# Storing sixteen cast weight chunks at their second use instead of their first

### Which function is being tuned?

```python
h = rms_norm(x, norm_g)
z = jnp.einsum("btd,de->bte", h, w_in) + b_in           # one projection, 13 column ranges
mq, mk, mv, mo, mz, mi, mf, aq, ak, av, az, gm, ga = jnp.split(z, points, axis=-1)
h_m = mlstm_branch(mq, mk, mv, mo, mi, mf, ...)          # causal conv + SiLU on q, k; chunkwise memory
h_a = band_attention_prompt(q, k, v, rel_bias)           # own 64-chunk and 8 before it
u_m = jnp.einsum("btc,cd->btd", h_m * jax.nn.silu(mz), w_bm)
u_a = jnp.einsum("btc,cd->btd", h_a * jax.nn.silu(az), w_ba)
mix = jax.nn.sigmoid(gm) * u_m + jax.nn.sigmoid(ga) * u_a
y = x + jnp.einsum("btd,de->bte", mix, w_out)
```

### Which lines change?

Before, `first` is the load number at which a chunk is cast and stored, and a later load is a reload. Now `stored` takes its place: for the pieces mo, mz, aq and mv it is the second load of the chunk, for all others still the first. Every load up to and including it is a cast by GpSimd's queue, the store follows only that one, and the reloads come after it. For the sixteen chunks tile 0 has a cast and no store, tile 1 a cast and a store, and tiles 2 to 7 reloads as before. So there are 84 casts in place of 68, 460 reloads in place of 476, and 68 stores as before.

```diff
+STORED_LATE = ("mo", "mz", "aq", "mv",)
...
-def with_stores(order, LN, loads, first):
+def with_stores(order, LN, loads, stored):
...
-            if first[loads[q]] == q and q not in seen:
+            if stored[loads[q]] == q and q not in seen:
...
-    first = {}
+    stored, seen = {}, set()
     for k, piece in enumerate(loads):
-        first.setdefault(piece, k)
+        if piece in seen or PIECES[piece[0]] not in STORED_LATE:
+            stored.setdefault(piece, k)
+        seen.add(piece)
...
-            return f"{'c' if FIRST[LOADS[q]] == q else 'l'}_c{PLACE[q]}", q
+            return f"{'c' if q <= STORED[LOADS[q]] else 'l'}_c{PLACE[q]}", q
...
                 if kind == "wl":
                     q = s[1]
-                    if FIRST[LOADS[q]] == q:
+                    if q <= STORED[LOADS[q]]:
                         if NEED[q] is not None:
                             W.wait_ge(*at("p_acc", LAST_USE[NEED[q]]))
-                            if FIRST[LOADS[NEED[q]]] == NEED[q]:
+                            if STORED[LOADS[NEED[q]]] == NEED[q]:
                                 W.wait_ge(*at(f"s_w{PLACE[NEED[q]]}", NEED[q]))
                         g, c = LOADS[q]
                         pool.dma_start(out=chunk(q), in_=w_all[4 * g + c]).then_inc(*tick(*arrival(q), 16))
...
-                    q0, x, (g, c) = FIRST[LOADS[q]], NEED[q], LOADS[q]
-                    if q0 != q:
+                    q0, x, (g, c) = STORED[LOADS[q]], NEED[q], LOADS[q]
+                    if q > q0:
                         W.wait_ge(*at(f"s_w{PLACE[q0]}", q0))
                         W.wait_ge(*at("p_acc", LAST_USE[x]))
-                        if FIRST[LOADS[x]] == x:
+                        if STORED[LOADS[x]] == x:
                             W.wait_ge(*at(f"s_w{PLACE[x]}", x))
                         sp.dma_start(out=chunk(q), in_=wscr[4 * g + c]).then_inc(*tick(*arrival(q), 16))
```

More of the change, by code:

```diff
@@ L358, in plan @@
             place.append(w)
-    first = {}
+    stored, seen = {}, set()
     for k, piece in enumerate(loads):
-        first.setdefault(piece, k)
-    out = with_stores(out, LN, loads, first)
-    return out, banks_of(out), LN, loads, place, need, last_use, first
-ORDER, BANK, LOADNO, LOADS, PLACE, NEED, LAST_USE, FIRST = plan()
+        if piece in seen or PIECES[piece[0]] not in STORED_LATE:
+            stored.setdefault(piece, k)
+        seen.add(piece)
+    out = with_stores(out, LN, loads, stored)
+    return out, banks_of(out), LN, loads, place, need, last_use, stored
+ORDER, BANK, LOADNO, LOADS, PLACE, NEED, LAST_USE, STORED = plan()
 def numbered(test):
```

### Where does the old version spend its time?

How to read it: one execution, slowest core, us unless ns; L and a number is a source line. 1 busy time by engine, 2 the same in 40 slices (tenths; PEclk the granted TensorE clock), 3 DMA queues, 4 the chain that set the end, 5 groups by cost and what they waited for, 6 DMA issues and landing times.

```text
span 1324.1 us, 29640 instructions; the slowest of 8 cores (1319.1 to 1324.1 us)
## 1 busy us (share of the span) xinstructions
PE 1243.5 (94%) x8782; PEld 647.9 (49%) x8782; DVE 840.8 (63%) x1565; ACT 806.2 (61%) x1642; POOL 337.5 (25%) x524
## 2 busy tenths in 40 slices
PE   2948989989999999999999999999999999999996
PEld 1423455445544555445554455445544555445552
DVE  4377475744787468864687568764787468864533
ACT  2756757655656666675766555765766666776420
POOL 5313241244321232222221132123221232131321
PEclk9969989999999999999999999999999999999998
DMA  9988683498763556466463656446563646565471
GB/s 194 236 150 180 145 140 91 103 180 239 198 211 115 185 153 193 141 206 203 134 214 106 204 162 198 162 131 189 151 201 116 187 136 196 164 196 183 150 222 63
DMA packets 125673, 222.69 MB, mean 168 GB/s; under 512 B 22396, under 2 KB 24208, under 8 KB 125264
## 3 DMA queue, kind: packets, MB, share of 16 engines
q1 hardware_dynamic: 104384, 197.18, 48.6%
q0 software_dynamic: 20384, 22.36, 11.4%
q10 hardware_dynamic: 752, 1.27, 0.4%
HBM read 200.79 MB, written 40.17 MB: 182 GB/s over the span
## 4 chain that ended last, share of the span: by engine, by line
PE 84%; DVE 5%; issue 5%; ACT 3%; POOL 2%; DVEq 0%; ACTq 0%; POOLq 0%
PE ps_B L721 43%; PE ps_B L733 8%; PE ps_B L905 8%; PE ps_B L893 8%; PE ps_B L818 5%; PE ps_B L834 2%; DVE sb_CA L1281 2%; PE ps_B L734 2%; PE ps_B L705 1%; PE ps_B L744 1%; PE ps_B L712 1%; POOL sb_mixT L1602 1%; PE ps_B L782 1%; PE ps_B L754 1%; PE ps_B L797 1%
## 5 line engine op out<-in xcount | busy, mean ns | idle before, releaser
L721 PE MATMUL ps_B<-sb_hT,sb_ring 128*128 128x512 bf16 x2816 | 676.1, 385 | 12.9 <-ACT sb_QR L1030 5.4
L721 PEld LDWEIGHTS ps_B<-sb_hT,sb_ring 128*128 128x128 bf16 x2816 | 262.5, 99 | 293.5 <-issue 38.9
L1130 ACT ACTIVATE sb_PT<-ps_B 128x512 bf16<-128x512 f32 x280 | 167.0, 601 | 74.3 <-PE ps_B L818 71.6
L1281 DVE SCALAR_TENSOR_TENSOR sb_CA<-sb_zr,sb_cpack,sb_CA 128x512 f32<-128x512 bf16 x192 | 146.9, 767 | 22.5 <-ACT sb_mixT L991 4.9
L1602 POOL TENSOR_TENSOR sb_mixT<-sb_scr 128x512 bf16<-128x512 f32 x64 | 86.4, 1350 | 221.5 <-DVE sb_scr L1464 202.5
L905 PE MATMUL ps_B<-sb_ring,sb_mixT 128*128 128x512 bf16 x512 | 123.6, 386 | 8.9 <-POOL sb_mixT L1602 8.0
L733 PE MATMUL ps_B<-sb_ring,sb_hT 128*128 128x512 bf16 x512 | 120.9, 379 | 0.0
L1044 ACT ACTIVATE sb_thg<-ps_B,sb_bfm_h 128x512 bf16<-128x512 f32 x120 | 83.0, 692 | 61.8 <-PE ps_B L721 59.8
L1464 DVE SCALAR_TENSOR_TENSOR sb_scr<-sb_thg,ps_B 128x512 f32<-128x512 bf16 x120 | 80.9, 685 | 62.5 <-PE ps_B L893 53.5
L818 PEld LDWEIGHTS ps_B<-sb_aqT,sb_KTr 128*128 128x128 bf16 x1120 | 82.6, 99 | 58.5 <-issue 6.4
L818 PE MATMUL ps_B<-sb_aqT,sb_KTr 128*128 128x128 bf16 x1120 | 107.9, 220 | 3.5 <-DVE sb_KTr L1361 3.5
(11 more groups left out here) (255 smaller groups left out, 1849.2 us busy)
## 6 DMA issues: line engine op xcount, KB each, us to landing
sb_ring<-wscr SPq DMA_DIRECT2D x476, 256.0 KB, 3.5
sb_ring<-w_all POOLq DMA_DIRECT2D x68, 256.0 KB, 9.4
wscr<-sb_ring SPq DMA_DIRECT2D x68, 256.0 KB, 6.2
sb_xin<-x_p SPq DMA_DIRECT2D x30, 512.0 KB, 4.7
sb_ybuf<-x_p SPq DMA_DIRECT2D x56, 256.0 KB, 3.9
y_p<-sb_ybuf SPq DMA_DIRECT2D x56, 256.0 KB, 2.6
v_p<-sb_stage SPq DMA_DIRECT2D x8, 256.0 KB, 2.1
k_p<-sb_KTr POOLq DMA_DIRECT2D x2, 1024.0 KB, 5.4
```

The source lines that it names most:

```text
L721: i = pe.matmul(bank(s)[:, 0:NT], lhsT=wv[:, kc, :], rhs=hTv[p][:, kc, 0:NT], start=(kc == 0), stop=(kc == 7))
L1130: act.activation(out=PT[:, nb * 512:(nb + 1) * 512], in_=bank(s)[:, :], func=AF.Exp, scale=0.125) \
L1281: dve.scalar_tensor_tensor(out=acc, in0=zr[z][:, jt:jt + 512], scalar=cw[:, ch * 4 + jt:ch * 4 + jt + 1], in1=acc, op0=ALU.mult, op1=ALU.a ...
```

### What were the times without the change?

| what | value |
|---|---|
| median of 3 runs | 1324.09 us (1323.48 to 1325.68) |
| the profiled execution | 1325.67 us, its span 1324.1 us on the slowest core |
| TensorE busy | 1243.5 us, 94% of the span |
| VectorE, ScalarE, GpSimd busy | 840.8, 806.2, 337.5 us |
| casts (`ring` from `w_all`) | 68 of 256 KB in bf16, median 9.4 us to landing |
| stores (`wscr` from `ring`) | 68 of 256 KB, 6.2 us |
| reloads (`ring` from `wscr`) | 476 of 256 KB, 3.5 us |

### Faster or slower?

Run time stayed within half a per cent, up by 0.35%.

The kernel became slower: 1331.07 us against 1325.91 us for the kernel before on the same chips, and the ratio is 1.0035 (95% interval 1.002 to 1.005), so 3 to 7 us where I had forecast a gain of 4. Each median is over eight runs, in some of which the cores of one die ran at a lower clock; the ratios leave those runs out, and where every run was so, as in the last two experiments, I read the four cores of the other die alone.

A forecast was written before the change was run, and what follows sets the result against it. The prediction took TensorE to bound the whole span, but full DMA engines and late weights, beside compute, to hold it in tile 0. From 1324 us it took 7 us gained and 3 us lost: 1320 us, range 1311 to 1329 us.

The forecast's parts named there:

- the early stretch: Tile 0, 40 to 80 us: DMA engines full, weights late; about eight stores removed there, 6 us given to the end.
- The bill of tile 1: Tile 1: sixteen reloads become casts (14 us more DMA time), sixteen stores return (14 us); 3 us taken as lost.
- the ring's lead: Tile 1: loading weights ahead of use was to hide most of the added DMA time, leaving 3 us lost.
- The prices of the transfers: From queue shares at 240 to 280 us: 0.87 us of all engines per 0.26 MB store or reload, 1.72 us per cast.
- the slower end: The outcome of a slower kernel, chance 0.28; its strongest case was mo and mz overfilling tile 1, ending at 1329 us.
- the rival that ends at 1329 us: Tile 1: mo and mz add 14 us DMA time, half becomes TensorE waiting; early idle is the gate chain's own; slower 0.28.
- a gain of 7 us: Removed first-use stores: 6 us from those before 80 us, 1 us from the other eight; chance of a faster kernel 0.50.

The follow-up runs named there:

- the last two experiments: Against the full change: sixteen stores at second use without second casts, 1323.5 us; second casts with those stores reading a constant tile, 1327.3 us (slowest of four cores, medians).

### Why was the prediction wrong?

**It took the early stretch for bound by the DMA engines, and that step failed.** From 40 to 80 us the DMA engines were full (share 1.09), and TensorE stood idle twice, for 5.43 and 10.00 us, with compute named as the releaser. I said that the weights were late too, and gave 6 us of the removed DMA time to the end. In the changed kernel the idle pieces are 5.43 and 10.23 us; in a kernel with the sixteen stores left out altogether, and nothing put in their place, 5.43 and 10.01 us. Pieces that stay the same to within 0.23 us while the traffic of that stretch falls from 191 to 146 GB/s are not made by those stores; the profile had named compute as their releaser. GpSimd did wait for stores there (12 to 19 us in the first 90 us before, by core, and at most 0.5 us in the two other kernels), but TensorE came no earlier without these waits: its work just behind the second piece began at 83.7 us before and at 83.9 us in both others (medians of eight cores). The whole worth of the removed stores is what the kernel without them shows: a ratio of 0.9998 (0.9979 to 1.0018), 3 us at most, where I had counted 7 us. What remained of the traffic, casts above all, still filled the DMA engines (share 0.99), and no run took those away.

**What gain there was lay later and went with the clock.** From 150 to 160 us, core 6 of the kernel before and of the changed one (columns: stretch, PE, PEld, DVE, ACT, POOL busy, granted clock, DMA share, GB/s):

```profile
150.00:160.00 10.00, 8.31 (x64) 4.47 (x63) 5.42 (x12) 8.36 (x15) 2.93 (x7) 0.83 0.98 192
```

```profile
150.00:160.00 10.00, 8.31 (x69) 4.63 (x68) 4.41 (x9) 9.48 (x16) 3.65 (x8) 1.00 0.99 245
```

A clock of 0.83 here goes with a slower first 223 us: such cores reached the same weight load (number 1280) at 224.2 to 225.5 us before, the others at 220.3 to 222.6 us. Four of eight cores had it in the kernel before, two in the changed one, none of eight with only mo and mz moved, none with the stores left out, two with only aq and mv moved, three with the second casts of all four and no stores (one of these at 221.7 us all the same). The time is that of the slowest core, and two cores at 226.3 and 226.6 us are enough to lose this gain. That it is the second casts of aq and mv (DMA share 0.98 from 160 to 200 us on core 0) that leave such cores is a guess from one profile of each kernel, and the other executions speak against it: with only mo and mz moved, 15 of 88 core spans were 1327.5 us or more, and a quick core's 1318 to 1320 us with the largest step of any profile (6.7 us) on top come to less, so slow starts probably occur there too.

**A slow start and the step on one core give the long executions.** This is an estimate; no profile of the changed kernel caught both on one core. A core with the slow start spanned up to 1324.1 us before, and the step adds up to 6.2 us, which would be 1330 us; the slowest core of the usual execution of the changed kernel spanned 1329.6 us. In the kernel whose sixteen stores read a constant tile, two cores did have both and spanned 1328.8 and 1331.8 us.

**The bill of tile 1 was named, but its size and its way were wrong.** I took 3 us as lost there and called the rest hidden by the ring's lead, the distance by which weights are loaded ahead of their use. The weights did come in time: from 285 to 340 us TensorE had no wait for a DMA on any core. What came late was the mLSTM state. The loss is a step of up to 6.2 us in one place: 100 weight loads near 320 us that took 13.0 us on every core before took 14.5, 13.0, 14.9, 13.0, 13.0, 19.2, 13.0 and 19.0 us. That is the main cause of the slower kernel. With mo and mz alone moved, the step is there and the kernel is 0.28% slower (1.0019 to 1.0038); with aq and mv alone, it is absent and the kernel is 0.10% slower (1.0001 to 1.0019).

**How it comes about.** On core 5 from 290 to 335 us the two DMA queues went from 82% to 102% of the engines' time: 11 casts in place of 5. The median store, 5.8 us from issue to landing before, took 11.9 us. In that stretch GpSimd waited 9.8 us for stores to land before it could issue casts into their places, and before the change not at all. It works in order, so its own additions and the update of the mLSTM state came late, ScalarE waited 7.67 us for that state, TensorE stopped for 3.55 us, and ran the next eight matmuls at half clock (3.49 us in place of 1.89). The casts that count are not the new ones. They are the first casts of two chunks of `wout0`, which GpSimd issues at the same point of its list in both kernels. The first of them waits for the store of wb1's third chunk, also in both kernels. Before, that store took 4.7 to 6.9 us and landed 3 to 5 us ahead of the cast on every core; after, it took 8.4 to 15.6 us. The second waits for the moved store of mo's third chunk. The Trainium skill, page "DMA: Bandwidth & Descriptors", section "SWDGE vs HWDGE vs iDMA", says that a cast during DMA can only be issued from GpSimd; all 84 casts here are, and no run tried another engine.

All eight cores agree. On the four with the step (1.5, 1.9, 6.2 and 6.0 us) the two casts were held by stores for 3.6, 3.9, 6.5 and 6.2 us, and the state update was late by 1.5, 1.9, 4.6 and 4.1 us. On the four without it they were held for 2.1 us at most, and the update was on time. The same holds for all 64 cores of the eight profiles: there is no step without a late state update. Where the update was up to 2.7 us late the step is as long as the lateness; where it was 2.9 us late or more the step is 0.9 to 2.4 us longer still, and the granted clock had fallen (0.92 to 0.96 from 290 to 335 us).

**Both halves are needed.** With the second casts but without the sixteen stores the kernel took the time of before (ratio 1.0000, 0.9991 to 1.0010): the store of wb1's third chunk took 12.0 to 13.7 us, its cast was held for 2.9 us at most, and the stretch took 13.0 to 13.8 us. With the stores at the second use but reloads in place of the second casts, that store took 6.7 to 8.0 us and the stretch 13.0 us on the four cores read. With both, but the stores read from a constant tile so that they held no place in the ring, the stretch took 13.7, 18.8, 18.6 and 19.3 us; there one cast was held for 1.6, 5.6, 4.5 and 6.5 us by that same old store, which took 13.3 to 18.1 us. So the traffic of casts and stores together is enough for the step: it slows a store that was there before. The places held by the moved stores are not needed for it, but in the changed kernel they add to it: the wait for mo's third chunk held GpSimd for another 2.0, 2.3, 3.0 and 2.4 us on the four cores with the step.

**What was sized rightly.** The prices of the transfers: I had 1.72 us of the DMA engines' time for a cast and 0.87 us for a store or reload. By the queues' shares on core 5 from 290 to 335 us they were 0.562 x 45 / 3.78 x 0.262 = 1.75 us and 0.459 x 45 / 6.60 x 0.262 = 0.82 us. The mechanism of the slower end was in the text too, 14 us of DMA time added to a full stretch and half of it turned to waiting, as the rival that ends at 1329 us. Its size was near: a step of up to 6.2 us against 7. But it speaks of DMA time only. That GpSimd's casts can hold compute back behind them stood in the prediction too, for the first tile, where no run shows it to cost anything. And I gave the slower end less weight than a gain of 7 us that rested on one reading of a full DMA share, and that reading was never weighed against the releasers in the same rows.

**What stays open.** Why a store lands later on some cores than on others: cores 1, 3, 4 and 6 of the changed kernel had as full a DMA (1.03 to 1.05) and no step; their median store took 6.5 to 9.6 us, that of the four others 10.3 to 12.0 us. That GpSimd's order is needed for the step is read from its waits and from the late state update on every core with a step; it was not isolated by moving the casts within its list. How often the slow start comes, and what brings it, was not tested.

### What carries over to other kernels?

A full DMA share beside an idle TensorE is no proof that it waits for data: where the profile names a compute releaser, believe it until a run without the traffic says otherwise. Before work is moved into a later stretch, look whether the later stretch is the fuller one; here tile 1 with a share of 0.94 had no room for what tile 0 did not miss. And look for the waits for a landing that are already there, and for their slack: here a cast that GpSimd had always issued ahead of its own arithmetic had 3 to 5 us to spare over an old store, and the traffic of other pieces used them up. Count what stands behind such a cast in the list of its engine.

### What did the runs show of the hardware?

A store of 256 KB took 5.8 us in the median from issue to landing at a DMA share of 0.83 and 11.9 us at 1.03, on the same core number and from 290 to 335 us in both, and one core at 1.04 still had 6.5 us: near full, the landing time says more than the share. One and the same store of the list went from 6.2 to 14.9 us on that core, and to 18.1 us on a core of the kernel with the constant tile. A stop of TensorE of 3.55 us was followed by eight matmuls at 1.2 GHz and made a step of 6.2 us in all: 2.65 us more than the stop itself, of which a second wait (0.42 us, on ScalarE) is a part and the lower clock most of the rest (1.60 us on those eight matmuls alone). On the two cores with a step of 1.5 and 1.9 us the granted clock stayed at 1.00 from 290 to 335 us.
